# Block order between attention ticks, a later norm of the second layer's keys, and the last four slabs by token halves

### What is the reference?

```python
def even_layer(x, ...):
    h = rms_norm(x, norm_g) @ w_in
    p_in, p_gate, dq, dk, dv, d_gate, iq, ik, iw = split_cols(h, EVEN_SPLITS)
    ...
    return x + jnp.concatenate([py, dy], axis=-1) @ w_out

def odd_layer(x, ...):
    q, k, v, gate = split_cols(rms_norm(x, norm_g) @ w_in, ODD_SPLITS)
    q, k = rms_norm(q, q_gain), rms_norm(k, k_gain)      # per head
    o = swa_sink_attention(q, k, v, sinks, rel_bias)
    return x + (jax.nn.silu(gate) * o) @ w_out

def second_block(x, ...):
    ...
    x = x + (g_a * y_a + g_b * y_b + g_c * y_c) @ w_out
    h = rms_norm_2(x, norm_mlp_g)
    x = x + jnp.square(jax.nn.relu(h @ w_mlp_up)) @ w_mlp_down
    return rms_norm_2(x, final_g)
```

### What does the change do?

In the ticked projections TensorE takes the highs of four slabs and then their lows, with two ticks in each part. VectorE runs ticks 0 and 1 ahead of its first two splits, ScalarE runs tick 0 behind two splits and the others behind four. The inverse norm of the second layer's keys moves from tick 5 to tick 8, and the first key head from tick 6 to tick 9. TensorE's third block waits for a signal of its own (`first_left`) instead of `psum_free`. In the pooled product VectorE multiplies ahead of its split, and in the paired residual blocks it ticks ahead of its split. The last four slabs are passed twice by TensorE, once for each half of the tokens, and the last norm, the scalings and the stores are done for each half by itself, with stores of 512 KB instead of 256 KB.

```diff
--- before.py
+++ after.py
@@ -81,6 +81,7 @@
 L2_VAR = (11, 21, 35, 52)
 L2_ROOT = (11, 21, 35, 53)
 L2_START = (13, 27, 41, 55)
+L2_KEYS, L2_HEADS = 8, (9, 10, 12, 13)
 
 
 L3_CONV, L3_GATES, L3_LRU, L3_SC = 28, 48, 59, 48
...
@@ -401,12 +403,13 @@
                 for k in range(AHEAD):
                     sp.wait_ge(lo_ready, AHEAD * i + (k + 1 - AHEAD))
                     sp.dma_start(RAW[:, k, :], w_in[AHEAD * i + k]).then_inc(raw_full[k], 16)
-            for q in range(ROUNDS):
-                c = slice(WIDE * q, WIDE * q + WIDE)
-                for h in range(2):
-                    sp.wait_ge(out_ready[h], q + 1)
-                    sp.dma_start(out[:, h, c], Y[:, h, c]).then_inc(out_done, 16)
-            sp.wait_ge(out_done, 16 * 2 * ROUNDS)
+            for h in range(2):
+                sp.wait_ge(out_ready, 2 * h + 1)
+                sp.dma_start(out[:, h, 0:2 * WIDE], Y[:, h, 0:2 * WIDE]).then_inc(out_done, 16)
+                sp.wait_ge(third_ready, h + 1)
+                sp.wait_ge(out_ready, 2 * h + 2)
+                sp.dma_start(out[:, h, 2 * WIDE:], Y[:, h, 2 * WIDE:]).then_inc(out_done, 16)
+            sp.wait_ge(out_done, 16 * 4)
 
 
         @block.tensor
@@ -434,7 +437,10 @@
 
             def open_block():
 
-                if blk.base >= 2:
+
+                if blk.base == 2 and blk.i is None:
+                    pe.wait_ge(first_left, 1)
+                elif blk.base >= 2:
                     pe.wait_ge(psum_free, blk.value - 1)
                 blk.add()
                 return blk.base - 1
@@ -445,7 +451,7 @@
 
 
                 ps = halves_of(open_block())
-                for group in [(j,) for j in range(nkt // 4)] if tick or ready or tiles is not None else [range(nkt // 4)]:
+                for group in [(j,) for j in range(nkt // 4)] if ready or tiles is not None else [range(nkt // 4)]:
                     for i, j in enumerate(group):
                         if ready is not None:
                             done, before, step = ready
@@ -459,6 +465,8 @@
                                 mm = pe.matmul(ps[:, n], wh[:, k, n * P:(n + 1) * P], R2[:, k0 + 4 * j + k],
                                                start=(j == 0 and k == 0), stop=False, skip_group_check=True)
                         mm.then_inc(highs_used, 1)
+                        if tick and j % 2:
+                            tick(j // 2)
                     for j in group:
                         wl = WL[:, take_sub()].rearrange("p (k n) -> p k n", k=4)
                         for k in range(4):
@@ -468,8 +476,8 @@
                                                stop=(4 * j + k == nkt - 1), skip_group_check=True)
                         mm.then_inc(subs_used, 1)
                         sub.add()
-                        if tick:
-                            tick(j)
+                        if tick and j % 2:
+                            tick(2 + j // 2)
 
             def by_token(first=None, last=False):
 
@@ -481,28 +489,43 @@
                     return pe.matmul(ps[:, h], g[:, 2 * j + k, h * P:(h + 1) * P], w[:, k],
                                      start=start, stop=stop, skip_group_check=True)
 
-                for j in range(8):
+                def highs(slot, j, h, k):
+                    w = WH[:, slot].rearrange("p (k n) -> p k n", k=2)
+                    held(GH, h, w, j, k, start=(j == 0 and k == 0))
+                    return held(GL, h, w, j, k)
+
+                def lows(slot, j, h):
+                    w = WL[:, slot].rearrange("p (k n) -> p k n", k=2)
+                    for k in range(2):
+                        mm = held(GH, h, w, j, k, stop=(j == 7 and k == 1))
+                    return mm
+
+                for j in range(4 if last else 8):
                     if first is not None:
                         pe.wait_ge(gl_ready, first + j)
                     pe.wait_ge(hi_ready, sub.value + 1)
-                    wh = WH[:, sub.base % AHEAD].rearrange("p (k n) -> p k n", k=2)
-                    wl = WL[:, sub.base % AHEAD].rearrange("p (k n) -> p k n", k=2)
-
-                    for turn in ((0,), (1,)) if last and j == 7 else ((0, 1),):
-                        for k in range(2):
-                            for h in turn:
-                                held(GH, h, wh, j, k, start=(j == 0 and k == 0))
-                                mm = held(GL, h, wh, j, k)
-                        if turn[-1]:
-                            mm.then_inc(highs_used, 1)
-                        take_sub()
-                        for h in turn:
-                            for k in range(2):
-                                mm = held(GH, h, wl, j, k, stop=(j == 7 and k == 1))
-                        if not turn[-1]:
-                            mm.then_inc(half_done, 1)
+                    for k in range(2):
+                        for h in range(2):
+                            mm = highs(sub.base % AHEAD, j, h, k)
+                    mm.then_inc(highs_used, 1)
+                    take_sub()
+                    for h in range(2):
+                        mm = lows(sub.base % AHEAD, j, h)
                     mm.then_inc(subs_used, 1)
                     sub.add()
+                if last:
+
+                    for h in range(2):
+                        for j in range(4, 8):
+                            slot = (sub.base + j - 4) % AHEAD
+                            pe.wait_ge(lo_ready, sub.value + j - 3)
+                            for k in range(2):
+                                highs(slot, j, h, k)
+                            mm = lows(slot, j, h)
+                            if h:
+                                mm.then_inc(subs_used, 1)
+                        if h == 0:
+                            mm.then_inc(half_done, 1)
 
             def gemm_pair(R2, tiles, waits, tick):
 
@@ -818,7 +841,14 @@
 
             def block_splits(tick=None, subs=4):
 
-                splits(subs, tick)
+                if tick:
+                    splits(2)
+                    tick(0)
+                    splits(2)
+                    for j in range(1, 4):
+                        tick(j)
+                else:
+                    splits(subs)
                 leave_low(subs)
 
             def leave_low(subs):
@@ -990,7 +1020,7 @@
                 if n == 2:
                     act.wait_ge(psum_free, L1_BLOCKS + 1)
                     act.activation(KSQ2[:, :, :], KV2[:, 0:2, :], ACT.Square).then_inc(once["ksq2"], 1)
-                if n == 5:
+                if n == L2_KEYS:
                     root(TF[:, :].rearrange("p (a t) -> p a t", a=2), o_sb[:, :].rearrange("p (a t) -> p a t", a=2))
                 if n + 1 in L2_SUMS:
                     j = L2_SUMS.index(n + 1)
@@ -1144,15 +1174,16 @@
                             wide_splits(8)
             for q in range(ROUNDS):
                 splits(min(8, n_subs - sub.base))
-                act.wait_ge(half_added, q + 1)
-                last_square(q, 0)
-                act.wait_ge(psum_free, blk.add())
-                last_square(q, 1)
-            root(LAST_RS[:, 0, :], LAST_RS[:, 1, :])
-            act.wait_ge(last_rs, 1)
-            for q in range(ROUNDS):
-                c = slice(WIDE * q, WIDE * q + WIDE)
-                act.activation(Y[:, 0, c], Y[:, 0, c], ACT.Copy, scale=LAST_RS[:, 2, 0:1]).then_inc(out_ready[0], 1)
+                blk.add()
+                for h in range(2):
+                    act.wait_ge(*((psum_free, blk.value) if h else (half_added, q + 1)))
+                    last_square(q, h)
+                    if q == ROUNDS - 1:
+                        root(LAST_RS[:, h, 0:1], LAST_RS[:, h, 1:2])
+                        act.wait_ge(last_rs, h + 1)
+                        c = slice(2 * WIDE, 3 * WIDE)
+                        act.activation(Y[:, h, c], Y[:, h, c], ACT.Copy, scale=LAST_RS[:, h, 2:3])\
+                           .then_inc(third_ready, 1)
 
 
         @block.vector
@@ -1176,6 +1207,15 @@
                     if tick:
                         tick(j)
 
+            def block_splits(tick):
+
+                tick(0)
+                tick(1)
+                splits(2)
+                tick(2)
+                splits(2)
+                tick(3)
+
             def step(ins):
 
                 ins.then_inc(dve_step, 1)
@@ -1253,26 +1293,22 @@
                 step(dve.tensor_tensor(X[:, s, :], ps[:, :, 0, :], X[:, s, :], ALU.add))
                 dve.tensor_tensor(X[:, s, :], ps[:, :, 1, :], X[:, s, :], ALU.add).then_inc(psum_free, 1)
 
-            def add_tokens(q, last=False):
-
-
-                if last and q == ROUNDS - 1:
-                    dve.wait_ge(half_done, 1)
+            def add_tokens(q, half=None):
+
+
+                ps = block_done(8).rearrange("p (h n) t -> p h (n t)", h=2)
                 for h in range(2):
-                    if h or not (last and q == ROUNDS - 1):
-                        dve.wait_ge(subs_used, used.value + 8)
```

(82 more changed lines are left out.)

### What did one profiled run look like?

How to read it: one execution, slowest core, us unless ns; L and a number is a source line. 1 busy time by engine, 2 the same in 40 slices (tenths; PEclk the granted TensorE clock), 3 DMA queues, 4 the chain that set the end, 5 groups by cost and what they waited for, 6 DMA issues and landing times.

```text
span 2327.4 us, 38342 instructions
## 1 busy us (share of the span) xinstructions
PE 2307.4 (99%) x13836; PEld 2019.0 (87%) x13836; DVE 1515.1 (65%) x1839; ACT 1189.7 (51%) x1589; POOL 111.4 (5%) x92
## 2 busy tenths in 40 slices
PE   9999999999999999999999999999999999999997
PEld 8888898888898888888888888888888888888886
DVE  7678768777758556688755666667554555555554
ACT  6445744466654444457554544544544543543543
POOL 0004012000013000000000000012000000000000
PEclk9999999999999999999999999999999999999999
DMA  7555545554445555455555555555565565565563
GB/s 252 172 175 169 168 159 187 181 165 156 156 153 199 191 192 176 155 185 177 184 199 178 199 179 199 178 192 199 182 207 189 182 204 184 191 198 180 196 197 132
DMA packets 117668, 425.89 MB, mean 183 GB/s; under 512 B 13407, under 2 KB 13687, under 8 KB 117416
## 3 DMA queue, kind: packets, MB, share of 16 engines
q1 hardware_dynamic: 114624, 415.29, 53.5%
q0 software_dynamic: 2256, 8.48, 1.1%
q10 hardware_dynamic: 664, 0.39, 0.1%
HBM read 421.92 MB, written 2.18 MB: 182 GB/s over the span
## 4 chain that ended last, share of the span: by engine, by line
PE 96%; DVE 2%; ACT 1%; DMA 0%; issue 0%; SPq 0%; ACTq 0%; DVEq 0%
PE GP L459 48%; PE GP L466 25%; PE GP L481 15%; PE PT L551 1%; PE GP L419 1%; PE GP L420 1%; PE GP L421 1%; PE OP L427 1%; PE LOG L572 1%; DMA X<-x_dram 0%; DVE WL L1173 0%; ACT WH L814 0%; PE LOG L626 0%; PE PT L427 0%; DVE G L1239 0%
## 5 line engine op out<-in xcount | busy, mean ns | idle before, releaser
L1173 DVE TENSOR_TENSOR WL<-RAW,WH 128x1024 fp32r<-128x1024 f32 x784 | 949.9, 1241 | 687.9 <-ACT WH L814 401.0
L814 ACT ACTIVATE WH<-RAW 128x1024 fp32r<-128x1024 f32 x784 | 815.7, 1055 | 625.4 <-PE GP L459 319.9
L459 PE MATMUL GP<-H,WH 128*128 128x512 f32 x4064 | 993.0, 394 | 0.3 <-DVE S L1203 0.3
L459 PEld LDWEIGHTS GP<-H,WH 128*128 128x128 f32 x4064 | 744.0, 189 | 152.9 <-issue 6.4
L466 PEld LDWEIGHTS GP<-H,WL 128*128 128x128 f32 x4064 | 528.6, 191 | 24.5
L466 PE MATMUL GP<-H,WL 128*128 128x256 f32 x4064 | 535.6, 283 | 0.0
L481 PE MATMUL GP<-WH,G 128*128 128x512 f32 x1024 | 253.3, 389 | 0.0
L481 PEld LDWEIGHTS GP<-WH,G 128*128 128x128 f32 x1024 | 192.0, 188 | 39.6
L459 PE MATMUL GP<-G,WH 128*128 128x512 f32 x768 | 180.7, 390 | 0.0
L830 ACT ACTIVATE LO<-GP 128x512 f32<-128x512 f32 x151 | 88.8, 588 | 162.4 <-PE GP L466 162.3
L459 PEld LDWEIGHTS GP<-G,WH 128*128 128x128 f32 x768 | 142.0, 188 | 28.0
(11 more groups left out here) (246 smaller groups left out, 1370.8 us busy)
## 6 DMA issues: line engine op xcount, KB each, us to landing
RAW<-w_dram SPq DMA_DIRECT2D x784, 512.0 KB, 4.2
B<-bias_rows POOLq DMA_DIRECT2D x14, 512.0 KB, 4.5
X<-x_dram SPq DMA_DIRECT2D x4, 512.0 KB, 7.9
y_dram<-Y SPq DMA_DIRECT2D x8, 256.0 KB, 2.9
GAIN<-final_dram POOLq DMA_DIRECT2D x1, 1024.0 KB, 5.9
ONEHOT<-onehot_dram ACTq DMA_DIRECT2D x1, 148.5 KB
small<-small_dram ACTq DMA_DIRECT2D x1, 114.0 KB, 9.3
ident<-const_dram ACTq DMA_DIRECT2D x1, 64.0 KB
```

The costliest lines, as they stand in the source:

```text
L459: mm = pe.matmul(ps[:, n], wh[:, k, n * P:(n + 1) * P], R2[:, k0 + 4 * j + k], start=(j == 0 and k == 0), stop=False, skip_group_check=True)
L814: act.activation(WH[:, slot], RAW[:, slot], ACT.Copy).then_inc(hi_ready, 1)
L1173: dve.tensor_tensor(WL[:, slot], RAW[:, slot], WH[:, slot].bitcast(F32), ALU.subtract)\
```

### How fast was the old version?

| what | value |
|---|---|
| median of 3 runs | 2329.22 us (2326.7 to 2330.72) |
| profiled execution: its own time | 2329.22 us |
| profiled execution: span of the trace | 2327.4 us |
| TensorE matmuls busy | 2307.4 us, 99% |
| VectorE busy | 1515.1 us, 65% |
| ScalarE busy | 1189.7 us, 51% |
| chain that ended last | 96% TensorE, 2% VectorE, 1% ScalarE |
| mean of one slab's split | ScalarE 1055 ns, VectorE 1241 ns |
| one 512-column product of the last slabs | 0.227 us apart, 12 to a slab |
| last matmul of the trace ends | 2314.55 us |

### Did it help?

The edit saved 0.51% of the run time.

The kernel after took 2316.22 us (median of 5 runs, 2315.88 to 2317.46) against 2329.03 us before (5 runs, 2326.7 to 2330.72) on the same chip: a ratio of 0.9949, 95% interval 0.9937 to 0.9960, so 12.8 us less. The profiled execution after has a span of 2315.7 us against 2327.4 us, 11.7 us less.

A forecast was written before the change was run, and what follows sets the result against it. The prediction took TensorE, 99% busy, to bound the kernel. Order 2.8, start 0.9, pooled product 1.2 and tail 2.2 us sum to 7.1 us, less about 0.6 us of new waits: 2329.2 to 2322.7 us, range 2316 to 2330 us.

The forecast's parts named there:

- a cheaper matmul order: Blocks with attention woven in: four slabs take 11.11 us by block against 11.16 us, 2.8 us over 56 blocks.
- two shorter waits: TensorE's first wait for the sum of squares, at most 0.9 us less, and its pooled product wait, about 1.2 us less.
- a shorter tail: After the last matmul: gain products leave the path, scalings shrink, half 0's norm hides, larger last store costs 0.5 us; net 2.2 us.
- the likeliest case: Whole kernel: 2322.7 us predicted; faster by over 0.2% 0.62, within 0.2% 0.28, slower 0.10.
- The pooled product's wait: TensorE's 1.7 us wait shrinks by about 1.2 us, as VectorE no longer splits a slab (1.24 us) ahead of the product.
- The start: TensorE's 2.0 us wait for the sum of squares: one more slab of highs fits ahead, worth at most 0.9 us.
- Block order: Highs of four slabs, then their lows, in 56 blocks: 0.05 us less per block, 2.8 us in all.
- new waits: Small new waits, place not given, taken off the summed gain: about 0.6 us.
- The danger that was named: Unevenly spaced attention pieces: inputs 0.9 us late about 16 times, 14 us, giving about 2337 us; slower had chance 0.10.

### Why the gain was twice what was forecast

The forecast was 2322.7 us, 6.5 us less than before, from four terms: a cheaper matmul order, two shorter waits, and a shorter tail. The kernel took 2316.2 us, 12.8 us less (11.7 us between the two traces). The direction was right, the likeliest case was not, and the measured time lies at the very bottom of the range: that the range still held it is partly luck, since the largest term was half of what came and one term was not there at all. The main cause of the gain is the tail: the output of 2.10 MB no longer leaves in one piece behind the last norm, and that, with the shorter arithmetic there, is 4.46 of the 11.7 us.

- **The tail was priced at 2.2 us and gave 4.46 us; this is the largest part of the outcome.** The prediction counted what VectorE and ScalarE no longer do behind the last matmul (the four gain products and part of the scalings) and charged 0.5 us for larger stores; its own figures add up to 2.1 us. The gain products came as priced: the reduction that opens the norm starts 1.52 us behind the last matmul instead of 3.17 us. The scalings gave nothing: from the reduction to the first store it is 2.48 us (2.44 before), because the first store leaves behind the first scaling and the others run beside the transfer. The term that was left out is the transfer itself: before, the whole output of 2.10 MB leaves behind the last norm, 5.5 us at about 380 GB/s. With two halves, the first half leaves while the last matmuls and then the second half's norm run, and from the first store of the tail to the end it is 4.39 us instead of 7.24 us. With the stores of the first half held back and all else as in the new kernel, the tail went from 8.39 to 10.98 us, so the hidden transfer is 2.6 us. With four stores instead of eight in the old kernel, the time was unchanged (ratio 1.0002), so it is the bytes and not the number of stores.
- **The later norm of layer two's keys was priced at nothing and gave about 2.4 us between two traces, of which 0.9 us is the wait itself.** In the old kernel, VectorE's reciprocal (3.4 us) delays a block's exit and so the query squares; TensorE waited 0.87 us, and then its next eight highs (products with a slab's high part) took 2.98 us (2.05 with the norm moved) and its lows 1.56 us (0.95) at a granted clock of 0.5. The wait stood in the trace as a 0.9 us line; what it cost behind itself did not. With this part alone in the old kernel, layer two went from 350.90 to 348.44 us, and the kernel from 2329.0 to 2326.5 us (ratio 0.9992, 0.9982 to 1.0001). The stretch at half clock stood behind this wait in three traces of four. In the new kernel a wait of 0.6 us for the query squares is left, without such a stretch.
- **The pooled product's wait was priced at 1.2 us and gave about 1.9 us in layer one, with 0.9 us more for its like in layer two.** The reason was right, one split of 1.24 us stood in front of the product. The second wait, 0.7 us, was in the same list and was not counted. With this part alone, both waits vanished and the kernel took 2325.0 us (ratio 0.9983, 0.9974 to 0.9993).
- **The start was priced at 0.9 us, and two things lie in it.** One more slab of highs ahead of the first sum of squares is the 0.9 us, by the slab's own rows; no run has this part alone. Beside it the traced execution of the old kernel lost 1.6 us at half clock behind its wait of 2.0 us, and three other traces with the old start did not. Two of these have an otherwise unchanged layer one, and it took 368.4 instead of 369.3 us in both: 0.9 us less and not 1.6, as the third block then waited 0.5 us for `psum_free`, which the change's own signal avoids. With throwaway matmuls in the first wait the pace stayed full and the kernel gained nothing measurable (ratio 0.9997).
- **Block order was priced at 2.8 us less 0.6 us of new waits, 2.2 us, and came near that.** With the old order (high and low of one slab before the next) put back in all but the first block the kernel took 2318.3 us, 2.1 us more than 2316.2 us; the intervals of the two ratios to the old kernel overlap, so the size is not sharp. The parts are not those of the forecast. Layer three gained 1.5 us (forecast 1.0 us), two attention waits of 0.6 to 0.7 us came in, layer two lost 0.9 us, and in layer one the traced execution lost 1.5 us to half clock behind the 64 products of two columns that now stand between lows, so that between the two traces only 0.6 us are left.

A part of the 12.8 us is the clock and not the work. Of 44 executions of the old kernel seven took 2326.7 to 2327.0 us, and all others 2328.2 us or more; of the new kernel's five, three took 2315.9 to 2316.2 us. These fastest groups, which had the highest mean clock where it is on record (0.998 and 0.999), are 10.6 us apart between their medians. So an estimate from these groups is that some 2 us of the gain are stretches at half clock that most executions of the old kernel have and most of the new one do not; the groups are read from times and mean clocks, not from traces.

The danger that was named, attention pieces spaced 3.7, 3.7, 1.9 and 1.9 us, is real but small: those waits are 1.3 us in the new trace, and 3.2 us in the trace with the held-back stores. What stays open: which stretches at half clock the untraced executions had, since one trace of each kernel was looked at.

### What carries over to other kernels?

At the end of a kernel, count the bytes that leave behind the last product as a term of its own, beside the arithmetic: splitting the last product so that half the output is final early hides that half's norm and its transfer, here the transfer mostly beside the other half's norm. Where TensorE is 99% busy, look at the granted clock in fine windows behind every wait and every run of narrow products; a wait of 0.9 us cost 2.4 us here in three traces of four. When one engine's long operation delays a whole chain, moving it by three ticks can be worth about as much as a better matmul order in 56 blocks (2.5 and 2.1 us between medians here). Before two traces are subtracted, see whether the clock fell in the one and not in the other.

### What was not expected of the hardware?

The granted clock fell to 0.50 (1.2 of 2.4 GHz) for about 3 us behind an idle time of only 0.87 us followed by 32 products of two columns, and, in the new kernel, behind 64 such products between lows with no idle time at all. It was so in three of four traces with the 0.87 us wait, in both traces with the 64 products between lows, and behind the old start's first wait (1.4 to 2.0 us) in one of four.

The stores ran at 355 to 430 GB/s in the slices that they filled. The Trainium skill, page "DMA: Bandwidth & Descriptors", section "Specifications", names 435 GB/s as the ceiling of the fabric; the highest slice here, 430 GB/s, agrees with it. The limit of about 358 GB/s per core that the same section names for HBM is half of what it gives for a stack; one core ran here, and it passed that figure in nearly every slice of the tail, so it was no limit here.
